# Output weights split inside the attention loop, with GpSimd taking low parts and squares, in a one-core hybrid encoder layer

**Trace summary.** The page is one execution under the profiler, slowest core; times in us unless marked ns, Lnnn a source line. Parts: engine busy times, 40 slices in busy tenths (PEclk is TensorE's granted clock), DMA queues, the critical chain, the costliest instruction groups (busy, mean ns, idle before and its releaser), DMA issues.

```text
span 2096.5 us, 27737 instructions
## 1 busy us (share of the span) xinstructions
PE 2014.3 (96%) x10730; PEld 1547.2 (74%) x10730; DVE 1625.1 (78%) x1174; ACT 1337.3 (64%) x1024; POOL 76.8 (4%) x38
## 2 busy tenths in 40 slices
PE   6999999969499999999999999999999999999998
PEld 5899998758367777777777777777777777777775
DVE  4247766764778888888888888888888888888886
ACT  4234433642277777778777777777777777777774
POOL 0000000000200000000000000000000000000000
PEclk9999999979699999999999999999999999999999
DMA  5222224046479999999999999999999999999994
GB/s 155 74 67 77 89 76 146 1 132 231 168 269 365 389 362 394 357 388 369 382 374 379 387 361 390 357 391 366 384 378 367 393 362 392 360 388 368 375 383 149
DMA packets 192274, 618.27 MB, mean 295 GB/s; under 512 B 13408, under 2 KB 37984, under 8 KB 192224
## 3 DMA queue, kind: packets, MB, share of 16 engines
q1 hardware_dynamic: 188640, 604.99, 77.0%
q0 software_dynamic: 3584, 12.58, 2.6%
HBM read 597.09 MB, written 20.45 MB: 295 GB/s over the span
## 4 chain that ended last, share of the span: by engine, by line
PE 94%; DVE 3%; ACT 1%; DMA 1%; issue 0%; SPq 0%; POOL 0%; ACTq 0%; POOLq 0%; DVEq 0%
PE pair L551 29%; PE pair L553 29%; PE pair L552 29%; PE pair L612 2%; PE pair L871 1%; PE pair L685 1%; PE pair L763 1%; PE pair L823 1%; PE pair L709 1%; PE pair L670 0%; DMA x_in<-x 0%; DVE neg_max L1405 0%; PE pair L652 0%; DMA xe<-moe_rows,token 0%; ACT probs L1025 0%
## 5 line engine op out<-in xcount | busy, mean ns | idle before, releaser
L1634 DVE TENSOR_TENSOR chunk_low<-ring,chunk_high 128x2048 fp32r<-128x2048 f32 (+1 forms) x382 | 1175.5, 3087 | 225.7 <-ACT chunk_high L1117 225.7
L1117 ACT ACTIVATE chunk_high<-ring 128x3072 fp32r<-128x3072 f32 (+1 forms) x384 | 979.5, 2559 | 214.4 <-PE pair L553 214.1
L551 PE MATMUL pair<-chunk_high,xe_high 128*96 128x512 f32 (+1 forms) x1536 | 579.9, 378 | 1.3 <-DVE xe_low L1628 1.3
L553 PE MATMUL pair<-chunk_high,xe_low 128*96 128x512 f32 (+1 forms) x1536 | 575.4, 375 | 0.0
L552 PE MATMUL pair<-chunk_low,xe_high 128*96 128x512 f32 (+1 forms) x1536 | 573.4, 373 | 0.0
L551 PEld LDWEIGHTS pair<-chunk_high,xe_high 128*96 128x96 f32 x1536 | 248.3, 162 | 90.1 <-DVE chunk_low L1634 2.5
L553 PEld LDWEIGHTS pair<-chunk_high,xe_low 128*96 128x96 f32 x1536 | 247.9, 161 | 90.5
L552 PEld LDWEIGHTS pair<-chunk_low,xe_high 128*96 128x96 f32 x1536 | 248.7, 162 | 87.5
L551 PE MATMUL pair<-chunk_high,hid_high 128*96 128x512 f32 x704 | 280.2, 398 | 0.0
L553 PE MATMUL pair<-chunk_high,hid_low 128*96 128x512 f32 x704 | 277.0, 393 | 0.0
L552 PE MATMUL pair<-chunk_low,hid_high 128*96 128x512 f32 x704 | 275.8, 392 | 0.0
(11 more groups left out here) (202 smaller groups left out, 1840.5 us busy)
## 6 DMA issues: line engine op xcount, KB each, us to landing
ring<-w SPq DMA_DIRECT2D x288, 1536.0 KB, 9.3
ring<-w SPq DMA_DIRECT2D x96, 1024.0 KB, 8.3
raw_w<-w_in SPq DMA_DIRECT2D x16, 1024.0 KB, 5.7
projected<-stage SPq DMA_DIRECT2D x36, 128.0 KB, 1.7
wo_raw<-w_out SPq DMA_DIRECT2D x8, 512.0 KB, 3.3
x_in<-x SPq DMA_DIRECT2D x6, 512.0 KB, 8.1
queries_and_keys<-qk_raw SPq DMA_DIRECT2D x8, 384.0 KB, 2.8
x_again<-x SPq DMA_DIRECT2D x6, 512.0 KB, 4.6
```

Of the source, the lines that this page charges most:

```text
L551: pe.matmul(dst, a_high, b_high, start=first, stop=False)
L553: return pe.matmul(dst, a_low, b_high, start=False, stop=last)
L1117: act.activation(ch[c % SPLIT][:, 0:n], ring[c % RING][:, 0:n], ACT.Copy).then_inc(ch_done, 1)
L1634: dve.tensor_tensor(cl[c % SPLIT][:, 0:n], ring[c % RING][:, 0:n], ch[c % SPLIT][:, 0:n].bitcast(F32), ALU.subtract).then_inc(cl_done, 1)
```

**Starting point.**

| | before |
|---|---|
| time, median of 3 runs | 2098.74 us (2098.46 to 2099.22) |
| profiled execution, its time / its span | 2098.74 us / 2096.5 us |
| PE busy | 2014.3 us (96%) |
| DVE busy | 1625.1 us (78%) |
| ACT busy | 1337.3 us (64%) |
| POOL busy | 76.8 us (4%) |
| attention loop, about | 349 to 444 us of the span |
| output projection on PE, about | 456 to 541 us |
| first expert's first product | 579.9 us |

**Reference program.**

```python
def hybrid_layer(x, ...):
    xn = rms_norm(x, norm1_w)
    proj = xn @ w_in
    hq, hf_f, hf_b, hi, hg, aq, ak, av = jnp.split(proj, split_points(), axis=-1)
    o_hg = hgrn2_bidirectional(hq, hf_f, hf_b, hi, hg, lb_f, lb_b, hg_norm_w)
    o_da = diff_attention(aq, ak, av, layer, q_norm_w, k_norm_w, lq1, lk1, lq2, lk2, subln_w)
    h = x + (jnp.concatenate([o_hg, o_da], axis=-1) @ w_out).astype(x.dtype)
    return h + expert_choice_moe(rms_norm(h, norm2_w), router_w, w1, w3, w2)
...
    # end of hgrn2_bidirectional
    gate = jax.nn.silu(hg.astype(f32).reshape(B, T, HG_HEADS, HG_VAL_DIM))
    o = rms_norm(o_fwd + o_bwd, norm_w) * gate
...
    # diff_attention, one query block, then the norm of the heads
        s = jnp.einsum('bqhcd,bkhcd->bhcqk', q_blk, k).astype(f32) * scale
        p = jax.nn.softmax(s, axis=-1)
        pd = p[:, :, 0] - lam * p[:, :, 1]
        return jnp.einsum('bhqk,bkhv->bqhv', pd, v32)
...
    o = rms_norm(o, subln_w) * (1.0 - lam_init)
...
def expert_choice_moe(h, router_w, w1, w3, w2):
    # n = 512 or 256 tokens, 16 experts, cap = 2 * n // 16
    aff = jax.nn.softmax((xt @ router_w).astype(jnp.float32), axis=-1)
    gates, idx = lax.top_k(aff.T, cap)
    # each expert: ye = (silu(xe @ w1) * (xe @ w3)) @ w2 * gate, added to its tokens
```

**Modification.** The output weights are loaded and split earlier: five of their eight 128-row pieces in units 10 to 14, with the high part on ACT and the low part on POOL, in SBUF that the keys and queries leave free; the last three wholly on POOL after the last GLA output. The squares for the head norms go from ACT to POOL. The GLA's units stand one unit earlier. The sample's head norms stand at units 20 to 22 instead of after the loop. Head norm weights are no longer multiplied in on DVE as rows, but given as a scale per partition to the copies of the transposed tile. The first tile's transposes and the first half of its output product stand inside the attention loop; tile transposes, copies and the router's work are reordered, with one more top-8 round ahead of the last tile's residual, the Exp table loaded ahead of use, and two of ACT's copies taken from DVE. At the start of the experts one weight chunk is loaded behind the first gather, and the last expert's result is copied and scattered in two halves.

```diff
-GLA_AT = 2
-OUT_AT = 12
-WO_AT = OUT_AT + TILES + 1
-NORM_AT = ATT_UNITS
+GLA_AT = 1
+OUT_AT = 11
+WO_EARLY = 5
+WO_AT = 10
+WO_BOTH_AT = {16: 5, 19: 6, 20: 7}
+NORM_AT = 20
+MIX_AT = 24
 PROBS = 3
-KDEC_BUFS = 6
+KDEC_BUFS = 2
...
-ROUNDS_DURING = 4
+ROUNDS_DURING = 5
...
-    norm_w = sb(perm, "head_norm_w", [P, 2, P])
+    norm_w = sb(perm, "head_norm_w", [P, 2])
...
-    gate = sb(gla, "gate", [P, HEADS, 2, T])
     keys = sb(gla, "keys", [P, HEADS, 2, T])
     q_fm = sb(gla, "q_fm", [P, HEADS, T])
+    gate = sb(gla, "gate", [P, HEADS, 2, T])
     att_t = sb(gla, "att_t", [P, HEADS, T])
...
+    wo_raw = [sb(att, f"wo_raw{i}", [P, D], side="right") for i in range(2)]
...
-    woh = sb(outp, "wo_high", [P, KT, D], F32R)
-    wol = sb(outp, "wo_low", [P, KT, D], F32R)
+    woh, wol = [None] * KT, [None] * KT
+
+    def w_out_parts(ks):
+        for k in ks:
+            woh[k] = sb(outp, f"wo_high{k}", [P, D], F32R)
+        for k in ks:
+            wol[k] = sb(outp, f"wo_low{k}", [P, D], F32R)
+
+    w_out_parts(range(4))
     hg = [sb(outp, f"hg{i}", [P, HW]) for i in range(2)]
+    w_out_parts(range(WO_EARLY, KT))
     x_again = [sb(outp, f"x_again{i}", [P, D]) for i in range(2)]
     mth = [sb(outp, f"mix_high{i}", [P, KT, P], F32R) for i in range(2)]
-    raw_out = ExitStack()
-    wo_raw = [sb(raw_out, f"wo_raw{i}", [P, D]) for i in range(2)]
-    raw_out.close()
     mtl = [sb(outp, f"mix_low{i}", [P, KT, P], F32R) for i in range(2)]
+    xtt = [sb(outp, "h_t0", [P, KT, P])]
+    w_out_parts(range(4, WO_EARLY))
+    xtt += [sb(outp, "h_t1", [P, KT, P])]
+    norm2_bc = sb(outp, "norm2_bc", [P, D])
...
+            def load_w_out(k):
+                if k >= 2:
+                    sp.wait_ge(wol_done, k - 1)
+                sp.dma_start(wo_raw[k % 2][:, :], w_out[tile(k), :]).then_inc(wo_in[k % 2], 16)
+
+            load_w_out(0)
+            load_w_out(1)
+            sp.wait_ge(kd_t, len(STATE_UNITS))
+            for i in range(2):
+                sp.dma_start(hg[i][:, :], tm_d[tile(ORDER[i]), HW:2 * HW]).then_inc(hg_in[i], 16)
+            for k in range(2, WO_EARLY + 1):
+                load_w_out(k)
             sp.wait_ge(go_mm, TILES)
-            for k in range(2):
-                sp.dma_start(wo_raw[k % 2][:, :], w_out[tile(k), :]).then_inc(wo_in[k % 2], 16)
-            for k in range(2):
-                sp.dma_start(hg[k][:, :], tm_d[tile(ORDER[k]), HW:2 * HW]).then_inc(hg_in[k], 16)
-                sp.dma_start(x_again[k][:, :], x[tile(ORDER[k]), :]).then_inc(xa_in[k], 16)
-            for k in range(2, KT):
-                sp.wait_ge(wol_done, k - 1)
-                sp.dma_start(wo_raw[k % 2][:, :], w_out[tile(k), :]).then_inc(wo_in[k % 2], 16)
-
-
-            sp.wait_ge(o_red, TILES)
+            for i in range(2):
+                sp.dma_start(x_again[i][:, :], x[tile(ORDER[i]), :]).then_inc(xa_in[i], 16)
+            for k in range(WO_EARLY + 1, KT):
+                load_w_out(k)
+
+
+            sp.wait_ge(sc_mm, ATT_UNITS)
...
-            for c in range(EARLY):
-                sp.wait_ge(early_low, c + 1)
-                load_chunk(sp, 0, c + RING)
-
-            sp.wait_ge(route_done, 3)
+            sp.wait_ge(early_low, 1)
+            load_chunk(sp, 0, RING)
+
+            sp.wait_ge(xe_in, 16)
             load_chunk(sp, 0, RING - 1)
+            sp.wait_ge(early_low, 2)
+            load_chunk(sp, 0, RING + 1)
...
+        def w_out_step(t, k):
+
+            if k == 0:
+                pe.wait_ge(mtl_done, t + 1)
+                if t == 0:
+                    pe.wait_ge(ex_done, ATT_UNITS)
+                if t >= 2:
+                    pe.wait_ge(h_sq, t - 1)
+            if t == 0:
+                pe.wait_ge(wol_done, k + 1)
+            if t >= 1 and k == 1:
+                transpose_h(t - 1)
+            if t >= 1 and k == 3:
+                logits(t - 1)
+            if t + 1 < TILES and k == 5:
+                transpose_mix(t + 1)
+            if t == SAMPLE_TILES and k == 6:
+                transpose_affinity(0)
+            for half in range(2):
+                cols = slice(half * 512, (half + 1) * 512)
+                mm = split_mm(pair[t % 2][:, cols], mth[t % 2][:, k, :], mtl[t % 2][:, k, :],
+                              woh[k][:, cols], wol[k][:, cols], k == 0, k == KT - 1)
+            if k == KT - 1:
+                mm.then_inc(wo_mm, 1)
+
         for a in range(ATT_UNITS + 3):
             if a < ATT_UNITS:
                 scores(a)
@@ -721,84 +816,17 @@
                 updates(a - GLA_AT - 1)
             if 0 <= a - OUT_AT < TILES:
                 hgrn_out(a - OUT_AT)
+            if a == MIX_AT:
+                transpose_mix(0)
+            if a > MIX_AT:
+                for k in range(2 * (a - MIX_AT - 1), 2 * (a - MIX_AT)):
+                    w_out_step(0, k)
             if a >= 3:
                 values(a - 3)
...
         for t in range(TILES):
-            if 1 <= t and t + 1 < TILES:
-                transpose_mix(t + 1)
-            pe.wait_ge(mtl_done, t + 1)
-            if t == 0:
-                pe.wait_ge(ex_done, ATT_UNITS)
-            if t >= 2:
-                pe.wait_ge(h_sq, t - 1)
-            for k in range(KT):
-                if t == 0:
-                    pe.wait_ge(wol_done, k + 1)
-                if t >= 1 and k == 1:
-                    transpose_h(t - 1)
-                if t >= 1 and k == 4:
-                    logits(t - 1)
-                if t == SAMPLE_TILES and k == KT - 1:
-                    transpose_affinity(0)
-                for half in range(2):
-                    cols = slice(half * 512, (half + 1) * 512)
-                    mm = split_mm(pair[t % 2][:, cols], mth[t % 2][:, k, :], mtl[t % 2][:, k, :],
-                                  woh[:, k, cols], wol[:, k, cols], k == 0, k == KT - 1)
-            mm.then_inc(wo_mm, 1)
+            for k in range(4 if t == 0 else 0, KT):
+                w_out_step(t, k)
...
+                    order = [(k, half) for k in range(W2_KT[j]) for half in range(2)]
+                    if last and c == CHUNKS - 1:
+                        order.sort(key=lambda item: item[1])
+                    for k, half in order:
                         kk = W2_AT[j] + k
-                        for half in range(2):
-                            cols = slice(half * 512, (half + 1) * 512)
-                            mm = split_mm(PD[0:SLOTS, cols], hid_h[:, kk, :], hid_l[:, kk, :],
-                                          hi[:, k, cols], lo[:, k, cols], kk == 0, kk == FT - 1)
+                        cols = slice(half * 512, (half + 1) * 512)
+                        mm = split_mm(PD[0:SLOTS, cols], hid_h[:, kk, :], hid_l[:, kk, :],
+                                      hi[:, k, cols], lo[:, k, cols], kk == 0, kk == FT - 1)
+                        if last and (kk, half) == (FT - 1, 0):
+                            mm.then_inc(y_half, 1)
...
-            if i >= 1:
-                act.wait_ge(g_red, i)
-            act.wait_ge(go_ev, i + 1)
-            act.activation(sq_o[:, 0:512], mixed[:, i, 0:512], ACT.Square).then_inc(g_sq, 1)
...
+            act.wait_ge(kd_t, len(STATE_UNITS))
+            act.activation(woh[k][:, :], wo_raw[k % 2][:, :], ACT.Copy).then_inc(woh_done, 1)
+
+        def mix_high(t):
+            act.wait_ge(mt_mm, t + 1)
+            if t >= 2:
+                act.wait_ge(wo_mm, t - 1)
+            for i in range(2):
+                ins = act.activation(mth[t % 2][:, 4 * i:4 * i + 4, :], mix_bank()[:, 4 * i:4 * i + 4, :], ACT.Copy,
+                                     scale=norm_w[:, i:i + 1])
+            ins.then_inc(mth_done, 1)
...
-            if done is not None:
-                attention_squares(done)
-            if 0 <= a - WO_AT < KT:
+            if 0 <= a - WO_AT < WO_EARLY:
                 w_out_high(a - WO_AT)
+            if a == MIX_AT + 1:
+                mix_high(0)
...
-        mix_high(0)
+        def exp_table():
+            act.activation(rstd1[:, 0:1], stat1[:, 0:1], ACT.Exp, scale=0.0)
+
         mix_high(1)
         for t in range(TILES):
             h_squares(t)
-            if t + 2 < TILES:
-                mix_high(t + 2)
-            h_first_half(t)
+            if t in (SAMPLE_TILES - 1, SAMPLE_TILES):
+                h_both_halves(t)
+            else:
+                h_first_half(t)
             h_root(t)
+            if t in (SAMPLE_TILES - 1, TILES - 1):
+                exp_table()
             logits(t)
             if t == SAMPLE_TILES - 1:
                 router_exp(0)
+            if t + 2 < TILES:
+                mix_high(t + 2)
...
-                    act.wait_ge(used, e * CHUNKS + (CHUNKS + SPLIT))
+                    if last:
+                        act.wait_ge(y_half, 1)
+                    else:
+                        act.wait_ge(used, e * CHUNKS + (CHUNKS + SPLIT))
                     act.wait_ge(y_free, e + 1)
                     for half in range(2):
```

(225 more changed lines are left out.)

38 lines of the change are left out of this document (6 added, 32 removed).

**Outcome.** New time over old: 0.9963, so close to no change.

The kernel takes 2091.19 us (2090.58 to 2093.11), against 2099.43 us (2098.46 to 2101.09) for the kernel before, with six runs of each: a ratio of 0.9963, 95% interval 0.9953 to 0.9974. It is faster by some 8 us, where 18 were forecast, and just outside the range. The profiled spans are 2096.5 us before and 2090.3 us after.

What follows compares the result with a forecast made beforehand. Where the change acts no engine is full: PE waits on DVE and ACT steps; the experts are bound by PE. 9 + 5 + 3.3 + 2 less 1.5, about 18 us, gave 2081 us, 8 times in 10 between 2071 and 2090.

Steps and rivals of the forecast that it cites:

- The hole on PE between the attention loop and the output projection: Before the first output product, PE's gap of 12.6 us was to give back about 9 us.
- The last attention units: Last units of the attention loop: about 5 us shorter, net of two ACT table loads and the norms on DVE.
- contention between DVE and POOL: In the attention loop, POOL's pieces were to hold up the difference of the probabilities, costing 1 to 2 us.
- The other five tiles: Output projection behind the first tile: these tiles and their transposes were to stay as they were.
- The tail of the routing: End of routing: 3.3 us from one top-8 round and one table load less, about 1 from the gather.
- The halved last scatter: End of the kernel: scattering the last expert's result in two halves was to give about 1 us.

**Why the prediction was wrong.**

The direction was right and the size was not: 18 us were forecast and about 8 measured, 2091.19 us against a range that ended at 2090 us. The profiled span is 6.2 us shorter, and the marks in the two traces say which terms failed.

- The hole on PE between the attention loop and the output projection was to give back 9 us. From the last unit's scores to the first output product it is 12.2 us instead of 24.9 us, 12.7 us gained. Part of that is only order, as value products and transposes now stand behind the first output product: from that product's start to the first residual (the addition of the layer's input to the first tile) it takes 15.0 us instead of 12.8 us, where no change was forecast. Together 10.4 us were gained, so this term was about right. The trace of before has two sets of transposes in the hole, at 445.74 and 454.63 us, and not the one that was read. With the head norms put back behind the loop the kernel took 2094.68 us, ratio 0.9984 to the kernel before for 0.9963, so the norms inside the loop do pay.
- The last attention units were to get 5 us shorter, less 1 to 2 us for contention between DVE and POOL. This step failed in sign: the last unit's scores start 5.7 us later, 5.1 us of it in the eight units of the prompt (25.3 us for 20.2 us, from the scores of the first to those of the last). Two things were wrong in it.
- The contention was named, and its size missed. The two groups of two-input DVE operations in the softmax went from 21.2 us to 31.4 us for the same work. With POOL copying instead of subtracting (the low parts then hold the raw weights, and no other engine's work changes) they took 25.1 us, the eight prompt units fell from 25.3 to 21.1 us and the time to a ratio of 0.9941. With the subtractions on DVE, 10.2 us more of work for it, the units fell to 21.9 us and the kernel took 2086.92 us against 2099.67 us before, ratio 0.9933. So the contention cost 3.4 to 4.2 us in these units, where 1.5 us stood in the sum.
- The 5 us did not come at all: even without POOL's subtractions these units took 21.1 and 21.9 us, no less than the 20.2 us of before. The forecast counted on all eight low parts, 9.8 us, standing in DVE's way in the last units. In the trace of before only two of them, 2.4 us, start ahead of the last unit's scores, and two more ahead of the last difference of the probabilities; the others stand behind, where the time saved belongs to the hole. Against the 2.4 us stand about 2.5 us of DVE's norm work, now ahead of the last unit's scores, and two table loads of 1.28 us on ACT. That is read from the rows and no run shows it alone: with the norms put behind the loop the eight units became only 0.4 us shorter. Whether the squares on POOL helped is open too: with them back on ACT the kernel took 2091.46 us, but ACT then waited 11.3 us for DVE's sums of the squares, which the change had left a unit too late for it.
- The other five tiles were said to stay. This step was wrong: from the first to the last residual they take 77.8 us instead of 72.2 us. DVE now mixes tile t+3 (norm and gate) ahead of the low part of tile t+2, and the mix waits for the gate rows, whose transfer of 256 KB is issued behind 1.5 MB of expert weights and lands 7.4 to 9.8 us after its issue. Before, the order of the transfers was the same, but the wait stood behind the low part and cost PE nothing. With the two transfers swapped the stretch was 74.0 us and the time 2088.99 us, ratio 0.9950. The forecast could have seen it: the new order on DVE, against the 12.2 us of waits for that transfer in the trace of before.
- The tail of the routing was forecast at 4.3 us and gave 4.9 us, but by luck in its parts: up to the start of the gather of token rows 2.3 us were gained instead of 3.3 us, and from there to the first expert product 2.6 us instead of 1 us. The halved last scatter was forecast at 1 us and the stretch behind the last product shrank by 1.6 us.

So the main cause is double. Two stretches that were to get shorter or stay became longer, the eight prompt units by 5.1 us and the five tiles by 5.6 us, and the runs show most of both. POOL's subtractions hold up DVE in a stretch that waits for DVE: 4.2 us less in the eight units with copies in their place, and 3.4 us less with the subtractions on DVE (where nothing in the loop was altered these units varied by 2.2 us). The reordered wait for the gate rows costs 3.8 us. Each was measured alone, and no kernel without both. Against the forecast there is a third part, as large as these: the 5 us from shorter units that never came. Its cause is argued from the trace and not shown.

TensorE's clock has a share in the 4.2 us. Over the eight units the granted clock was 0.94 before, 0.86 after and 1.00 with POOL copying, and PE was busy in them for 16.2 us after and 14.0 us with copies. After the change it fell to half speed when PE had waited 3.5 us, until 422.18 us. In a kernel whose loop is that of the change, the clock was 0.74 there and the units took 27.5 us. So the holds cost PE waiting and, it seems, up to 2.2 us of slower products; no run separates the two.

The Trainium skill says the contention as a rule: SBUF — State Buffer, in the section on the two separate sides, has a GpSimd operation that reads SBUF and a DVE operation with two SBUF inputs contend for one port pair, which the first to start holds for its whole instruction. The trace agrees: the DVE operation on one column, 0.22 us elsewhere, lasted from 413.29 us to 415.61 us, and POOL's subtraction from 413.25 to 415.60 us. The Trainium skill's Perfetto Trace Analysis, in its section on optimizing Scalar and DVE operations, says that moving work between DVE and GpSimd might not help. The runs agree: with the subtractions on POOL the ratio was 0.9963, with them on DVE 0.9933.

**What to carry to other kernels.**

Before work goes from DVE to POOL, look at which DVE operations with two SBUF inputs run in that stretch and whether anything waits for them: each can be held until POOL's instruction ends, so count POOL's duration (2.43 us here for a piece that DVE does in 1.22 us) and not only the DVE time that is freed. Before time is counted as saved in a stretch, find where each instruction of the group starts: a group's total over a window says nothing of which side of the mark it stands on. When the order on an in-order engine is changed, list for each operation moved forward what it waits for; a wait that was free behind the critical operation costs when it stands ahead of it. A small transfer that someone waits for belongs ahead of a large prefetch in the queue.

**What the runs showed of the hardware.**

- The size of the DVE operation does not matter for how long it is held: in the kernel after, one column took up to 2.32 us against 0.22 us. POOL operations with one input hold it too: with only copies and squares on POOL in the loop, a 256-column operation took 1.21 us instead of 0.48 us as it started 0.1 us behind one of POOL's copies, of 1.03 us. The rows are DVE's and POOL's timelines of that run:

```profile
424.60 1.21 DVE L1462 SCALAR_TENSOR_TENSOR probs<-probs,exp_r 128x256 f32<-128x256 f32 x1
```

```profile
424.50 1.03 POOL L1738 CAST wo_high<-wo_raw 128x1024 fp32r<-128x1024 f32 x1
```

- It works both ways: with the low parts on DVE, one square on POOL took 1.89 us instead of 1.04 us, as it started 0.22 us behind a DVE subtraction of 1.22 us. The rows are POOL's and DVE's timelines of that run.

```profile
412.42 1.89 POOL L1735 TENSOR_TENSOR sq_o<-mixed 128x512 f32<-128x512 f32 x1 [2.44 <-DVE head_ss L1522]
```

```profile
412.20 1.22 DVE L1505 TENSOR_TENSOR wo_low<-wo_raw,wo_high 128x1024 fp32r<-128x1024 f32 x1
```

- On POOL a copy of 128x1024 elements took 1.03 us at the least and the subtraction 2.34 us, on DVE the subtraction 1.22 us.
